# RWKV-7 time mixing inside a transformer stack: two products of a round become one wide product that opens it

## The chip, the cores and the metric

The kernel runs on one core of a Trainium2 chip. The metric is device time in microseconds (us), the median of several runs. Two more kinds of number come from one profiled execution: its own device time, and its span, which reaches from the first to the last instruction that the hardware profiler recorded.

## The reference, cut to what matters

The whole program is a block with neighbourhood attention and a convolution, an MLP, and two layers of SwiGLU halves around a mixer; x is 512 tokens by 1024 channels in fp32. The change touches the mixer of one layer, RWKV-7 time mixing, a recurrence over the tokens in 16 heads of 64 channels:

```python
def step(S, inp):
    r_t, w_t, k_t, v_t, kk_t, b_t = inp
    sa = jnp.einsum('bhij,bhj->bhi', S, -kk_t)
    S = (S * w_t[:, :, None, :] + sa[..., None] * b_t[:, :, None, :]
         + v_t[..., None] * k_t[:, :, None, :])
    y = jnp.einsum('bhij,bhj->bhi', S, r_t)
    return S, y
...
_, y = lax.scan(step, S0, xs)
```

Behind it stand a norm per head, a bonus term, a gate and the product with `w_o`.

## The kernel before, in words

Outside the mixer the kernel streams weight slabs and multiplies them in split precision; there TensorE (PE) is the engine that others wait on. The mixer works on eight **tiles** of 128 channels (two heads each), numbered m = 0 to 7. A tile's 512 tokens are eight chunks of 64. Within a chunk the recurrence becomes matrix products, and one of them needs the inverse of a unit triangular 64x64 matrix. The inverse X (and its transpose XT) is built by doubling: the first matrix comes from a masked product of the keys KK and b; then five levels follow, and level n is three PE jobs, `LYn` (KabT times X), `LXn` and `LTn` (the result put back into X and XT), each followed by an eviction on VectorE (DVE): a mask for LY, an addition for LX and LT.

The mixer's work is a list of **jobs** in a fixed order. `ROUND` (L358) lists the jobs of one round with an offset, so that round m works on tile m (its inverse), on tile m-1 (its state and output) and on m-2 and m+1. PE, DVE and ScalarE (ACT) each walk the same list (`ORDER`), and each takes from it, strictly in order, what is its own; so the order of DVE's evictions is that of the jobs in the list. GpSimd (POOL) prepares the next tile's keys, SyncE (SP) loads them. The jobs that matter here:

- `b0`, `b1` (tile m+1, at the end of a round): the products with b of chunks 0 to 3 and 4 to 7, N=192 columns per matmul. DVE evicts `KabT` (two masks) and `RbT`, ACT copies `bT` once DVE has done `RbT`.
- `X` (tile m+1, the round's last job): KK times b, 64 columns; DVE masks it (L1873) and adds the identity (L1875). `KKT` is KK transposed (a product with the identity), evicted by an ACT copy.
- `WU` (tile m-1): XT times [KKT | Kv], 128 columns; ACT evicts W and U. `MQ`: W times [bT | RbT], 128 columns; DVE evicts M (L1842) and Q (L1843), 128x512 each.
- `C`: chunk states, evicted by ACT (L1438); `S1` to `S6`: the steps from chunk to chunk, which need M and C. `gs`, `gq`, `gr`, `gx`: the norm of tile m-2. At `LY0` in the list ACT also makes `rk_sums` (L1398) and the next tile's `keys`, and at `gq` a square root; both stand ahead of its copy of C.

A matmul has 64 rows; the two heads of a tile lie in the upper and lower half of the partitions, and two matmuls, one per head, make a step (`by_head`, L825). Each is two records on PE, each with a weight load. Jobs in `CROSSED` write each head's result to the other half of the output partitions. `BESIDE` (L362) names pairs of neighbours that PE takes **in turn**, step by step, and `(alone, ones, twos)` says how: so many steps of the first job alone, then so many of each. With `alone` 0, PE waits for what both need before it starts either (`in_turn`, L947). What a job needs stands in `NEEDS` and is waited for in `ready` (L926): for LX0 it is LY0's eviction. A job also waits until the PSUM banks it gets are evicted; a planner gives each job the bank used longest ago (L427) and notes the last job in it (L429):

```python
b = min(range(free_from, 8 - wide), key=lambda b: (max(used[b:b + wide]), b))
BANK[job] = b
BANKS_BEFORE[job] = [in_bank[a] for a in range(b, b + wide) if a in in_bank]
```

Of the kernel before, what the change touches and what calls it, by code (L numbers as in the profile page):

```python
# [37 lines left out]
CH = 64  # L38
# [112 lines left out]
def build(nc, x_in, stream, vec_in, cst_in, spread_in, restart_in, bias_in, mask_in, swa_in,  # L151
          x_out):
    ctx = ExitStack()
    with ctx:
# [3 lines left out]
        def sem(name):  # L158
# [54 lines left out]
            "job_mm", "dve_jobs", "act_jobs", "pe_waited",  # L213
# [70 lines left out]
        made = 0  # L284
# [69 lines left out]
        def state_of(n):  # L354
# [3 lines left out]
        ROUND = [("WU", -1), ("KKT", 0), ("gs", -2), ("LY0", 0), ("gq", -2), ("MQ", -1), ("LX0", 0), ("C", -1), ("LT0", 0), ("S1", -1),  # L358
# [6 lines left out]
        RESULTS = {"WU": ("W", "U"), "MQ": ("M", "Q"), "K0": ("KakT0", "RkT0", "kT0"), "K1": ("KakT1", "RkT1", "kT1"),  # L365
                   "b0": ("KabT0", "RbT0", "bT0"), "b1": ("KabT1", "RbT1", "bT1")}
        CROSSED = ("kT", "bT", "vT", "KKT", "KabT", "X", "KakT", "RkT", "RbT", "MQ", "C", "Yo", "K0", "K1", "b0", "b1")
# [9 lines left out]
        ORDER = [("spread", 0), ("b0", 0), ("b1", 0), ("X", 0)]  # L377
# [56 lines left out]
        def wide_result(part, kind, m):  # L434
# [3 lines left out]
            if kind in ("WU", "MQ"):  # L438
                return ps[:, b:b + 2, :].rearrange("p x (n c) -> p (x n) c", c=128)[:, :, 64 * n:64 * n + 64]
            n = {"R": 0, "K": 1, "k": 2, "b": 2}[part[0]]  # L440
            return ps[:, b:b + 2, 0:384].rearrange("p x (y c) -> p x y c", c=192)[:, :, :, 64 * n:64 * n + 64]

# [183 lines left out]
        def _(pe):  # L626
# [194 lines left out]
            PRODUCTS = {"vT": ("v", None), "KKT": ("KK", None), "X": ("KK", "b"), "Kv": ("KakT", "vT"),  # L821
                        "C": ("kT", "vT", "bT", "U"), "Yo": ("vT", "RkT", "U", "RbT")}
            WIDE = {"WU": ("XT", "KKT", 2), "MQ": ("W", "bT", 2), "K0": ("K", "R", 3), "K1": ("K", "R", 3), "b0": ("b", "R", 3), "b1": ("b", "R", 3)}
# [13 lines left out]
            def rwkv_steps(kind, m):  # L837
# [26 lines left out]
                if kind in WIDE:  # L864
# [53 lines left out]
            def rwkv_pe(begin, end):  # L918
# [7 lines left out]
                def ready(kind, m):  # L926
# [192 lines left out]
        def _(act):  # L1119
# [273 lines left out]
            def rwkv_act_jobs():  # L1393

                for kind, m in ORDER:
# [28 lines left out]
                    for part in results_of(kind):  # L1424
# [3 lines left out]
                        if part == "W":  # L1428
                            inst = nc.scalar.copy(rw("W", m).rearrange("p (n t) -> p n t", t=CH), wide_result(part, kind, m))
# [711 lines left out]
```

## Time and profile before

| | |
|---|---|
| median of 3 runs | 3127.78 us (3124.02 to 3128.66) |
| the profiled execution's own time | 3125.7 us |
| its span | 3123.9 us |
| granted TensorE clock, mean share of full | 0.973 |
| PE busy, share of the span | 95% |
| DVE, ACT, POOL busy | 33%, 30%, 40% |
| the seven rounds of tiles 1 to 7, first WU to last S1 | 197 us of the span |

A busy share is a mean over the whole program; matmuls are pipelined and their ends modelled, so that PE counts as busy for a little longer than it works. In the rounds the question is what each job on PE waits for.

### The profile page before, as it was taken

What the parts mean: (1) busy time and instruction counts of PE and PEld (TensorE: products, weight loads), DVE (VectorE), ACT (ScalarE), POOL (GpSimd) and SP (SyncE); (2) the same over time, 40 slices, a digit from 0 to 9 for tenths busy, and PEclk for the clock granted to TensorE, in tenths of its full rate; (3) what the DMA queues carried; (4) which work ended last, traced back from release to release, by engine and by line L of the source; (5) the groups of instructions that cost most, each with busy time, mean ns of one, the idle gap of its engine ahead of it and who ended that gap; (6) DMA issues with size and microseconds to landing.
All of it is one profiled execution on the core that took longest, in us unless ns stands there. A gap on an engine that the chain in (4) does not pass through costs nothing.

```text
span 3123.9 us, 46089 instructions
## 1 busy us (share of the span) xinstructions
PE 2978.1 (95%) x19278; PEld 2366.0 (76%) x19278; DVE 1032.9 (33%) x1522; ACT 949.1 (30%) x1098; POOL 1263.0 (40%) x443
## 2 busy tenths in 40 slices
PE   7999999999999986999899999999999999999998
PEld 6768778887888864767787788886888867678886
DVE  4441242223212136424553511126211145431213
ACT  3243232222222226532332322223222236432222
POOL 4353334444344441242332344444444446534433
PEclk9999999999999988999999999999999999999999
DMA  4202222222222221341111222222222221112222
GB/s 177 95 28 95 94 81 94 95 95 88 87 94 94 95 81 74 128 162 50 44 48 49 77 98 91 98 94 75 95 87 102 86 85 41 68 68 95 94 94 81
DMA packets 42559, 271.63 MB, mean 87 GB/s; under 512 B 4736, under 2 KB 4864, under 8 KB 12704
## 3 DMA queue, kind: packets, MB, share of 16 engines
q1 hardware_dynamic: 39312, 252.64, 22.5%
q10 hardware_dynamic: 3088, 16.65, 1.4%
q8 instruction: 127, 2.08, 0.3%
q14 instruction: 32, 0.26, 0.0%
HBM read 254.59 MB, written 14.68 MB: 86 GB/s over the span
## 4 chain that ended last, share of the span: by engine, by line
issue 59%; PE 20%; POOL 17%; DVE 3%; DVEq 0%; POOLq 0%; ACT 0%; ACTq 0%
POOL w_lo L522 15%; PE ps L828 7%; PE ps L654 3%; PE ps L656 3%; PE ps L655 3%; POOL ybuf L595 1%; PE ps L741 1%; PE ps L781 1%; PE ps L718 1%; POOL x_res L622 1%; DVE work L1542 0%; PE ps L813 0%; PE ps L800 0%; PE ps L748 0%; DVE work L1625 0%
## 5 line engine op out<-in xcount | busy, mean ns | idle before, releaser
L522 POOL TENSOR_TENSOR w_lo<-w_raw,w_hi 128x2048 fp32r<-128x2048 f32 x220 | 1024.5, 4657 | 1555.3 <-ACT w_hi L1127 1545.8
L654 PE MATMUL ps<-act_hi,w_hi 128*128 128x512 f32 x2240 | 895.8, 400 | 42.8 <-DVE act_lo L1570 23.8
L655 PE MATMUL ps<-act_lo,w_hi 128*128 128x512 f32 x2240 | 889.6, 397 | 0.0
L656 PE MATMUL ps<-act_hi,w_lo 128*128 128x512 f32 x2240 | 888.8, 397 | 0.0
L1127 ACT CAST w_hi<-w_raw 128x2048 fp32r<-128x2048 f32 x219 | 417.3, 1906 | 1040.2 <-PE ps L656 1016.0
L654 PEld LDWEIGHTS ps<-act_hi,w_hi 128*128 128x128 f32 x2240 | 425.2, 190 | 155.2 <-POOL w_lo L522 26.4
L656 PEld LDWEIGHTS ps<-act_hi,w_lo 128*128 128x128 f32 x2240 | 425.5, 190 | 100.4
L655 PEld LDWEIGHTS ps<-act_lo,w_hi 128*128 128x128 f32 x2240 | 425.6, 190 | 99.7 <-issue 1.7
L654 PE MATMUL ps<-hid_hi,w_hi 128*128 128x512 f32 x1184 | 470.2, 397 | 9.4 <-POOL w_lo L522 8.4
L656 PE MATMUL ps<-hid_hi,w_lo 128*128 128x512 f32 x1184 | 467.7, 395 | 0.0
L655 PE MATMUL ps<-hid_lo,w_hi 128*128 128x512 f32 x1120 | 442.5, 395 | 0.0
L654 PEld LDWEIGHTS ps<-hid_hi,w_hi 128*128 128x128 f32 x1184 | 223.3, 189 | 66.7 <-POOL w_lo L522 11.8
L656 PEld LDWEIGHTS ps<-hid_hi,w_lo 128*128 128x128 f32 x1184 | 223.4, 189 | 52.4
L655 PEld LDWEIGHTS ps<-hid_lo,w_hi 128*128 128x128 f32 x1120 | 211.4, 189 | 48.9 <-issue 0.2
L828 PE MATMUL ps<-area 64*64 64x64 f32 (+3 forms) x4256 | 177.6, 246 | 15.9 <-issue 13.0
L828 PEld LDWEIGHTS ps<-area 64*64 64x64 f32 x4256 | 158.7, 140 | 38.3 <-issue 35.1
L1640 DVE TENSOR_TENSOR ps<-ps,scratch 128x1024 f32<-128x1024 f32 x60 | 74.0, 1232 | 308.3 <-PE ps L656 306.0
L1661 DVE TENSOR_TENSOR ps<-ps,work 128x1024 f32<-128x1024 f32 x44 | 54.2, 1233 | 308.7 <-PE ps L656 308.7
L1244 ACT ACTIVATE ps<-ps 128x1024 f32<-128x1024 f32 x44 | 44.3, 1008 | 318.6 <-DVE ps L1640 318.6
L595 POOL TENSOR_SCALAR ybuf<-ybuf,small 128x256 f32<-128x256 f32 x96 | 86.9, 923 | 22.2 <-DVE small L1705 21.2
L1640 DVE TENSOR_TENSOR work<-ps,scratch 128x1024 f32<-128x1024 f32 x52 | 63.7, 1225 | 78.0 <-ACT ps L1244 54.1
L1645 DVE TENSOR_TENSOR x_res<-ps,x_res 128x1024 f32 x20 | 24.5, 1225 | 174.6 <-PE ps L656 174.6
(253 smaller groups left out, 2451.7 us busy)
## 6 DMA issues: line engine op xcount, KB each, us to landing
w_raw<-stream SPq DMA_DIRECT2D x224, 1024.0 KB, 4.8
spill<-work ACTq DMA_DIRECT2D x5, 2048.0 KB, 7.0
scratch<-spill SPq DMA_DIRECT2D x24, 256.0 KB, 4.1
work<-bias_in SPq DMA_DIRECT2D x1, 3072.0 KB, 19.2
work<-spill SPq DMA_DIRECT2D x12, 256.0 KB, 3.3
x_res<-x_in SPq DMA_DIRECT2D x2, 1024.0 KB, 8.4
spill<-area ACTq DMA_DIRECT2D x4, 512.0 KB, 3.2
area<-spill SPq DMA_DIRECT2D x7, 256.0 KB, 5.2
```

Source lines behind the costliest of these rows:

```text
L522: tt(w_lo[:, s, :], w_raw[:, s, :], w_hi[:, s, :].bitcast(F32), ALU.subtract).then_inc(S["lo_made"], 1)
L595: inst = nc.gpsimd.tensor_scalar(p, p, tiny(RECIP, t, 4)[:, h:h + 1], None, ALU.mult)
L622: tt(x[:, k, :], x[:, k, :], work[:, k, :], ALU.add).then_inc(S["x_made"], 1)
L654: mm(out, wh, hi[:, k, :], start=(k == 0) if begin is None else begin, stop=False)
L655: mm(out, wh, lo[:, k, :], start=False, stop=False)
L656: return mm(out, wl, hi[:, k, :], start=False, stop=end)
L718: mm(ps[:, bank, :], c("ones"), cst[:, 0:512], start=True, stop=True)
L828: inst = mm(out[64 - a:128 - a] if crossed else out[a:b], lhs[a:b], rhs[a:b], start=start, stop=stop)
L1127: nc.scalar.copy(w_hi[:, 1 - s, :], w_raw[:, 1 - s, :]).then_inc(S["hi_made"], 1)
L1244: af(banks(0), banks(0), ACT.Silu).then_inc(S["gate_made"], 1)
L1640: return tt(dst, banks(2 * s), rms2, ALU.mult)
L1661: tt(banks(2), banks(2), work[:, 8:10, :], ALU.mult).then_inc(S["prod_made"], 1)
```

## The change

`X` and `KKT` become one job, `XK`: KK times [b | identity], 128 columns, with a copy of the identity put beside the area once so that one access pattern reaches both. It stands in the round of its own tile behind WU, alone; it is no longer taken in turn with WU. Its result lies in two banks; DVE makes X from one half, ACT copies KKT from the other and waits for DVE's X first. LY0 moves behind MQ and is taken in turn with it, LX0 in turn with C, and LT0 stands alone behind S1. The changed planner input gives the jobs other banks.

```diff
-        ROUND = [("WU", -1), ("KKT", 0), ("gs", -2), ("LY0", 0), ("gq", -2), ("MQ", -1), ("LX0", 0), ("C", -1), ("LT0", 0), ("S1", -1),
+        ROUND = [("WU", -1), ("XK", 0), ("gs", -2), ("MQ", -1), ("LY0", 0), ("gq", -2), ("C", -1), ("LX0", 0), ("S1", -1), ("LT0", 0),
...
-                 ("Kv", 0), ("LX3", 0), ("LT3", 0), ("LY4", 0), ("b0", 1), ("y", -1), ("sq", -1), ("LT4", 0), ("b1", 1), ("X", 1)]
-        BESIDE = {("WU", "KKT"): (0, 1, 1), ("MQ", "LX0"): (4, 1, 2), ("C", "LT0"): (0, 1, 1), ("LY1", "Yo"): (0, 2, 1),
+                 ("Kv", 0), ("LX3", 0), ("LT3", 0), ("LY4", 0), ("b0", 1), ("y", -1), ("sq", -1), ("LT4", 0), ("b1", 1)]
+        BESIDE = {("MQ", "LY0"): (4, 1, 2), ("C", "LX0"): (0, 1, 1), ("LY1", "Yo"): (0, 2, 1),
...
-        ORDER = [("spread", 0), ("b0", 0), ("b1", 0), ("X", 0)]
+        ORDER = [("spread", 0), ("b0", 0), ("b1", 0)]
...
-            WIDE = {"WU": ("XT", "KKT", 2), "MQ": ("W", "bT", 2), "K0": ("K", "R", 3), "K1": ("K", "R", 3), "b0": ("b", "R", 3), "b1": ("b", "R", 3)}
+            WIDE = {"WU": ("XT", "KKT", 2), "XK": ("KK", "b", 2), "MQ": ("W", "bT", 2), "K0": ("K", "R", 3), "K1": ("K", "R", 3), "b0": ("b", "R", 3), "b1": ("b", "R", 3)}
...
+                        if kind == "XK":
+                            rhs = beside_eye(chunk(rw("b", m), n))
...
+                        elif part == "KKT":
+                            act.wait_ge(S["dve_jobs"], OUT["X", m][1])
+                            inst = nc.scalar.copy(chunks_of(rw("KKT", m)), wide_result(part, kind, m))
...
+                    if kind == "XK":
+                        tt(chunks(rw("X", m)), wide_result("X", kind, m), mask("first"), ALU.mult)
+                        dve.drain()
+                        tt(chunks(rw("X", m)), chunks(rw("X", m)), mask("eye"), ALU.add).then_inc(S["dve_jobs"], 1)
+                        continue
```

On PE, the opening of tile 7's round stands before as follows; rows with 64x64 behind the 64x192 of b1 are X, 64x128 are WU and later MQ, `cst,area` is KKT, L847 is gs, 64x32 is LY0 and, from `work`, LX0.

```order
L828 MATMUL ps<-area 64x192 x2
L828 MATMUL ps<-area 64x64 x16
L828 MATMUL ps<-area 64x128 [waits dve_jobs,act_jobs]
L828 MATMUL ps<-area 64x128
L828 MATMUL ps<-cst,area 64x64 x2
...
L847 MATMUL ps<-cst,work 128x2 [waits gn_sq]
L847 MATMUL ps<-cst,work 128x2 x3
L828 MATMUL ps<-area 64x32 [waits dve_jobs]
L828 MATMUL ps<-area 64x32 x15
L828 MATMUL ps<-area 64x128 [waits act_jobs]
...
L828 MATMUL ps<-area 64x64 [waits act_jobs]
L828 MATMUL ps<-area 64x64 x3
L828 MATMUL ps<-area,work 64x32 x2
```

In the changed program, at the same place (L839 is the old L828, L858 the old L847):

```order
L839 MATMUL ps<-area 64x192 x2
L839 MATMUL ps<-area 64x128 [waits dve_jobs]
L839 MATMUL ps<-area 64x128 x31
L858 MATMUL ps<-cst,work 128x2 [waits gn_sq]
L858 MATMUL ps<-cst,work 128x2 x3
L839 MATMUL ps<-area 64x128 [waits dve_jobs,act_jobs]
L839 MATMUL ps<-area 64x128 x7
L839 MATMUL ps<-area 64x128 [waits dve_jobs]
...
L839 MATMUL ps<-area 64x64 [waits act_jobs,dve_jobs]
L839 MATMUL ps<-area 64x64 x3
L839 MATMUL ps<-work,area 64x32 x2
```

The X rows are gone, WU and XK are one run of 32 wide matmuls (16 each), LY0 has moved into MQ, and the first matmul of C, which waited for ACT alone, now waits for DVE too, since LX0 is taken in turn with it. Behind that piece S1 and then a lone LT0 follow.

On DVE, the evictions at the same place before: X (two rows), gs, LY0's mask, M and Q, LX0, LT0, S1.

```order
L1873 TENSOR_TENSOR area<-ps,cst 128x512
L1875 TENSOR_TENSOR area<-area,cst 128x512
L1834 TENSOR_SCALAR ybuf<-ps 128x8
L1880 TENSOR_TENSOR work<-ps,cst 128x128x2
L1842 TENSOR_TENSOR area<-area,ps 128x512
L1843 TENSOR_TENSOR area<-area,ps 128x512
L1883 TENSOR_TENSOR area<-ps,area 128x128x2
L1886 TENSOR_TENSOR area<-ps,area 128x128x2
L1838 TENSOR_TENSOR area<-ps,area 128x64
```

And now, with L1866 and L1868 for X, L1862 and L1863 for M and Q, L1901 for LY0's mask, L1904 for LX0, L1858 for S1, L1907 for LT0:

```order
L1866 TENSOR_TENSOR area<-ps,cst 128x512
L1868 TENSOR_TENSOR area<-area,cst 128x512
L1854 TENSOR_SCALAR ybuf<-ps 128x8
L1862 TENSOR_TENSOR area<-area,ps 128x512
L1863 TENSOR_TENSOR area<-area,ps 128x512
L1901 TENSOR_TENSOR work<-ps,cst 128x128x2
L1904 TENSOR_TENSOR area<-ps,area 128x128x2
L1858 TENSOR_TENSOR area<-ps,area 128x64
L1907 TENSOR_TENSOR area<-ps,area 128x128x2
```

LY0's mask has moved from ahead of M and Q to behind them, and S1 from behind LT0 to ahead of it.

## Rows read from the trace of the kernel before

**Rows 1.** Page, busy us (share of the span) and instructions of the engines.
```profile
PE 2978.1 (95%) x19278; PEld 2366.0 (76%) x19278; DVE 1032.9 (33%) x1522; ACT 949.1 (30%) x1098; POOL 1263.0 (40%) x443
```

**Rows 2.** Windows, rounds 1 to 7: span, busy us (x) per engine, clock, DMA, GB/s.
```profile
1445.90:1643.00 197.10, 179.49 (x5733) 159.10 (x5728) 108.98 (x261) 77.38 (x132) 70.31 (x58) 0.98 0.14 44
```

**Rows 3.** Waits of PE: rounds 1 to 7, opening of tile 1, opening of tile 7.
```profile
PE ps L828 <- issue: 15.6, 23, 1.7
...
PE ps L828 <- issue: 3.0, 3, 1.4
...
PE ps L828 <- issue: 1.3, 1, 1.3
```

**Rows 4.** DMA queue of PE's instructions, rounds 1 to 7: packets, MB, share.
```profile
q8 instruction: 46, 0.75, 1.6%
```

**Rows 5.** Windows, tile 4: between two waits, and the second wait.
```profile
1547.90:1551.56 3.66, 2.92 (x125) 2.72 (x125) 2.27 (x6) 3.22 (x5) 1.22 (x2) 1.00 0.02 4
1551.56:1552.78 1.22, 0.31 (x3) 0.12 (x1) 0.16 (x1) 0.46 (x1) 1.22 (x2) 1.00 0.00 0
```

**Rows 6.** Timeline of PE, opening of tile 7: start, us, instruction, count [idle before].
```profile
1632.42 1.10 PE L828 MATMUL ps<-area 64*64 64x64 f32 x32
...
1633.59 0.33 PE L828 MATMUL ps<-area 64*64 64x128 f32 x2
...
1635.48 1.05 PE L847 MATMUL ps<-cst,work 128*128 128x2 f32 x8
1636.51 2.06 PE L828 MATMUL ps<-area 64*64 64x32 f32 x50
1638.26 0.30 PE L828 MATMUL ps<-work,area 64*64 64x32 f32 x4
...
1639.15 0.24 PE L828 MATMUL ps<-area 64*64 64x64 f32 x1
```

**Rows 7.** Timeline of DVE, opening of tile 7.
```profile
1632.87 0.41 DVE L1886 TENSOR_TENSOR area<-ps,area 128x256 f32<-128x256 f32 x1
...
1634.96 0.68 DVE L1873 TENSOR_TENSOR area<-ps,cst 128x512 f32<-128x512 f32 x1
1635.72 0.69 DVE L1875 TENSOR_TENSOR area<-area,cst 128x512 f32<-128x512 f32 x1
...
1639.37 0.69 DVE L1842 TENSOR_TENSOR area<-area,ps 128x512 f32<-128x512 f32 x1 [1.28 <-PE ps L828]
1639.98 0.68 DVE L1843 TENSOR_TENSOR area<-area,ps 128x512 f32<-128x512 f32 x1
1640.58 0.42 DVE L1883 TENSOR_TENSOR area<-ps,area 128x256 f32<-128x256 f32 x1
```

**Rows 8.** Timeline of ACT, opening of tile 6, from LY0's end to the copy of C.
```profile
1608.24 0.40 ACT L1398 ACTIVATE ybuf<-cst,vecs 128x128 f32<-128x128 f32 x1 [1.34 <-PE ps L828]
...
1609.97 1.28 ACT L1414 ACT_TABLE_LOAD   x1
...
1611.99 0.56 ACT L1438 COPY area<-ps 128x512 f32<-128x512 f32 x1
```

**Rows 9.** Timeline of PE and of DVE, tile 6: S1, and the scan.
```profile
1612.66 0.85 PE L828 MATMUL ps<-area 64*64 64x64 f32 x26 [0.82 <-issue]
...
1612.29 1.52 DVE L1779 TENSOR_TENSOR_SCAN ybuf<-ybuf,scratch 128x512 f32<-128x512 f32 x1
```

**Rows 10.** Windows: half of MQ alone, all of MQ alone.
```profile
1637.38:1638.26 0.88, 0.88 (x28) 0.76 (x22) 0.43 (x1) 0.59 (x2) 0.00 (x0) 1.00 0.00 0
1676.44:1678.23 1.79, 1.79 (x33) 1.79 (x34) 0.00 (x0) 0.13 (x1) 0.00 (x0) 1.00 0.00 0
```

**Rows 11.** Timeline of ACT, b0's bT for tile 7; window of LT4 with b1.
```profile
1632.51 0.37 ACT L1434 COPY area<-ps 128x256 f32<-128x256 f32 x1 [4.49 <-DVE area L1852]
...
1630.96:1632.42 1.46, 1.46 (x55) 1.39 (x50) 1.09 (x4) 0.00 (x0) 0.00 (x0) 1.00 0.15 51
```

**Rows 12.** Windows, tile 5: a stretch at the lower clock.
```profile
1575.33:1578.75 3.42, 3.19 (x70) 3.19 (x72) 0.42 (x1) 2.49 (x4) 0.71 (x1) 0.50 0.03 9
```

More of the change, by code:

```diff
@@ L437, in wide_result @@
             n = results_of(kind).index(part)
-            if kind in ("WU", "MQ"):
+            if kind in ("WU", "MQ", "XK"):
                 return ps[:, b:b + 2, :].rearrange("p x (n c) -> p (x n) c", c=128)[:, :, 64 * n:64 * n + 64]
@@ L441, in wide_result, with chunks_of @@
             return ps[:, b:b + 2, 0:384].rearrange("p x (y c) -> p x y c", c=192)[:, :, :, 64 * n:64 * n + 64]
+        def chunks_of(tile):
+            return tile.rearrange("p (n t) -> p n t", t=CH)
         def half_tile(part, m):
@@ L870, in rwkv_steps @@
                         at = BANK[kind, m] + n // per_bank, width * (n % per_bank)
-                        rhs = rw_side_by_side(beside, m, count)[:, :, 64 * (first + n):64 * (first + n) + 64]
+                        if kind == "XK":
+                            rhs = beside_eye(chunk(rw("b", m), n))
+                        else:
+                            rhs = rw_side_by_side(beside, m, count)[:, :, 64 * (first + n):64 * (first + n) + 64]
                         yield by_head(ps[:, at[0], at[1]:at[1] + width], chunk(rw(name, m), first + n), rhs, crossed=kind in CROSSED)
@@ L935, in ready @@
                         pe.wait_ge(S["prep_done"], m + 1)
+                    if kind == "XK":
+                        made("eye_beside", 1)
                     if kind == "vT":
@@ L1428, in rwkv_act_jobs @@
                         if part == "W":
-                            inst = nc.scalar.copy(rw("W", m).rearrange("p (n t) -> p n t", t=CH), wide_result(part, kind, m))
+                            inst = nc.scalar.copy(chunks_of(rw("W", m)), wide_result(part, kind, m))
                         elif part == "U":
                             inst = af(rw("U", m).rearrange("p (n t) -> p n t", t=CH), wide_result(part, kind, m), ACT.Copy, scale=-1.0)
+                        elif part == "KKT":
+                            act.wait_ge(S["dve_jobs"], OUT["X", m][1])
+                            inst = nc.scalar.copy(chunks_of(rw("KKT", m)), wide_result(part, kind, m))
                         elif kind in RESULTS:
@@ L1804, in rwkv_dve_jobs @@
                 dve.wait_ge(S["v_spilled"], 64)
+                copy(eye_beside, c("eye")).then_inc(S["eye_beside"], 1)
                 for kind, m in ORDER[1:]:
@@ L1844, in rwkv_dve_jobs @@
                         continue
+                    if kind == "XK":
+                        tt(chunks(rw("X", m)), wide_result("X", kind, m), mask("first"), ALU.mult)
+                        dve.drain()
+                        tt(chunks(rw("X", m)), chunks(rw("X", m)), mask("eye"), ALU.add).then_inc(S["dve_jobs"], 1)
+                        continue
                     if kind in RESULTS:
@@ L1871, in rwkv_dve_jobs @@
                         inst = tt(kkc, kkc, p, ALU.mult)
-                    elif kind == "X":
-                        tt(chunks(rw("X", m)), chunks(p), mask("first"), ALU.mult)
-                        dve.drain()
-                        inst = tt(chunks(rw("X", m)), chunks(rw("X", m)), mask("eye"), ALU.add)
                     elif kind[:2] == "LY":
```

12 lines of the change are left out of this document (8 added, 4 removed).

## The prediction, on record before the changed kernel ran

> **What bounds the kernel now.** I first read the page: PE is busy for 95% of the span, DVE, ACT and POOL for 30 to 40% [rows 1]. Outside the mixer nothing is changed, so the question is only how long the seven rounds take in which tile m's inverse and tile m-1's state run together. The windows view gives them 197.1 us, with PE busy in 179.5 [rows 2]: whatever lengthens PE's list there lengthens the program, because DVE, ACT and POOL have slack over the round and the slabs behind it wait for the mixer. The view of PE's waits shows almost only "issue", 15.6 us in 23 waits [rows 3]. Two different things hide under that name.
>
> One is S1 waiting for ACT's copy of C: in tile 6 the copy ends at 1611.99 + 0.56 = 1612.55 and S1 starts at 1612.66 after 0.82 idle [rows 8, 9]. The whole of tile 7's 1.3 is of this kind, longer by half a microsecond because ACT casts a weight slab there [rows 3]. Seven of these make about 7 x 0.85 = 6 us.
>
> The other is PE standing still in the middle of a job. In tile 4 it stops for 1.22 us; up to it from the end of the stop before, it ran some 125 matmuls and 125 weight loads [rows 5]. The queue that brings PE's instructions moved 46 packets of 0.75 / 46 = 16 KB in these rounds [rows 4], one for some 250 of the 11,461 matmuls and loads of [rows 2]. I read these stops as PE waiting for its next packet of instructions: 15.6 - 6 = 9.5 us in all. The openings (WU to LY1) hold 13.2 us of "issue" in seven windows, of which the first and the last are shown [rows 3]; without the S1 waits some 7 of the 9.5 us.
>
> **The opening of a round before, from tile 7's clean one** [rows 6]. WU 1633.59; gs 1635.48, that is 1.89 us for WU and KKT in turn; LY0 1636.51, 1.03 for gs; LX0 1638.26. The row of 50 matmuls is LY0 (32) and the half of MQ that runs alone; the half takes 0.88 [rows 10], so LY0 takes 0.87 and MQ starts at 1637.38. C starts at 1639.15, 1.77 after MQ. S1 follows LY0's end by ACT's list: from L1398, some 0.1 after LY0's end, over `keys`, a table load of 1.28 and the affine to the copy of C, to S1: 1612.66 - 1608.24 = 4.42 [rows 8, 9]. LY0 occupies 1.06 (0.87 and the overlap with the next job), so S1 stands 1.89 + 1.03 + 1.06 + 0.1 + 4.42 = 8.5 us behind WU. LY1 follows S1.
>
> **The change part by part, per tile.**
>
> *X off PE's end of round.* Its 1.10 us are gone [rows 6]. But WU needs LT4's eviction, which ends at 1632.87 + 0.41 = 1633.28 [rows 7], 0.86 after X began; WU began at 1633.59. Without X, PE waits there: WU comes at most 0.2 earlier, I take -0.15. Bounds: 0 and -0.2.
>
> *WU and XK apart.* MQ, as wide and with as many matmuls, takes 1.79 alone at full clock [rows 10], so I take 1.75 each with a little overlap at the seam, 3.5 against 1.89: +1.6. The lower bound takes XK at the pace of a 64-column job, 1.10 [rows 6]: +1.0. At this point the Trainium skill's page "TensorEngine Tiling (Array Packing)", section "Tiling Modes", says that different tiles of the array can load weights and multiply in parallel; WU writes straight and XK crossed, so by that rule alone XK could run beside WU and the term would be near 0, the sum 11 us lower. The row says less: LY0 (straight) lasts 1.06 and MQ (crossed) begins 0.87 after it, so a job behind another overlaps by 0.2 [rows 6, 10]; only jobs taken in turn share the array. I keep +1.6.
>
> *LY0 no longer alone:* -0.87. It is taken in turn with MQ's second half, as LX0 was. X must be ready by then: two DVE operations from 0.15 behind XK, 1634.96 to 1636.41 or 1.45 [rows 7], against gs (1.03) and half of MQ (0.88). That fits by some 0.3 us: X costs nothing as long as gs stands between. In tile 1 it doesn't, and MQ waits there some 0.7.
>
> *The wait in front of C.* This is the new stall. C is taken in turn with LX0, so PE waits for LY0's mask before C's first matmul. On DVE that mask stands behind M and Q. M starts at 1639.37, 1.99 after MQ began, Q ends at 1640.66, and the operation behind it (now the mask, as long as the one of LX0 there, 0.42) ends at 1641.00 [rows 7]; add 0.12 for the semaphore and C starts 3.74 behind MQ where it was 1.77: **+1.97**. Before, LT0 stood beside C, which needed only the mask made long before M and Q. Bounds: 1.3 (Q alone behind MQ's end) to 2.1. Behind the stalled matmul on PE stand S1 and the whole chain of the round.
>
> *C to S1.* S1 now waits for both ways at once: LY0 ends 2.0 behind MQ's start, ACT's list adds 0.1 + 4.42: 6.5; by PE, 3.74 + 2.0 for C beside its partner + 0.8 for the copy: 6.55. Before: 5.6 - 0.87 = 4.7 behind MQ. So of the 1.97, S1 feels 1.97 - 0.15 = 1.8.
>
> *LT0 alone* between S1 and LY1, as LY0 was: +0.9.
>
> Sum per tile, LY1 behind WU: +1.6 - 0.87 + 1.97 - 0.15 + 0.9 = **+3.5**, in seven tiles **+24.3**, with the X term -1.0.
>
> *LY1's mask* now stands behind LT0's eviction and the scan, 1.2 to 1.5 us [rows 9], both begun when LY1 begins; LX1, some 2.0 later, may wait 0.1 to 0.3: +1.0 in all.
>
> *Banks.* By the planner's rule, b1 of tiles 4 and 7 now gets a bank in which b0 of the same tile lies (b0(7) on 1 and 2, b1(7) on 0 and 1); in the other tiles, and before, it doesn't. Then LT4, taken in turn with b1, waits for b0's evictions, the last of which is bT's copy, ending at 1632.88, where it started at 1630.96 [rows 11]. LT4 then takes up to 1.3 of the pair's 1.46, its eviction 0.41 and 0.2 of latencies: WU at 1635.0 instead of 1633.59, +1.4, twice: **+2.8**.
>
> *Instruction packets.* Each tile has 64 matmuls and loads fewer, and the opening has 3.5 us more for nearly the same list, with long waits in it. A packet that came late inside it before will mostly be there. Of the 7 us I take back 5.5; bounds 0 and 9.5.
>
> *Cover.* ACT's copy of KKT now waits for X; its reader is the next round's WU, 25 us later. POOL and SP follow the scan, now some 1.2 us later against LY1; `b0` needs them only at the round's end.
>
> **Sum against the profiled execution:** 24.3 - 1.0 + 1.0 + 2.8 - 5.5 = +21.6, so 3125.7 + 21.6 = 3147.3. The median of the runs is 2.1 above the profiled execution: 3149.4. I forecast **3148.5**.
>
> **The rivals.**
>
> *A, the instruction stops stay* (chance 0.17): then nothing is given back, +27, 3154. For it: the same 250 matmuls and loads per packet in the dense pairs behind LY1. Against it: the stops sit where PE's list runs without a wait. The Trainium skill's page "Runtime: NRT & Kernel Launch", section "Instruction fetch mechanics", calls the fetch at a block's boundary mostly hidden; by it the stops would be something else and there would be nothing to give back either, 3154 as well. The trace, with 1.22 us of standing still and no engine waited for, speaks against "hidden".
>
> *B, the lower clock* (0.09): more idle time at the opening may bring the granted clock down to 0.50 (1.2 GHz) as in tile 5, where a stop of the kind above preceded it [rows 12]. Such a stretch is 3.4 us and loses at most half, 1.7; one in each opening, +12: 3160. Against it: waits of 0.82 to 1.3 in each round left it at 1.00.
>
> *C, XK cheap and the stops gone* (0.1): XK at +1.0 or nearly hidden (the rule of the tiling page) and 9.5 instead of 5.5 given back: 4 to 7 us and 4 less, 3138.
>
> *D, the other side* (0.03): what binds the opening is the number of matmuls on PE, and M and Q are out of DVE's way when LY0 ends. Then 32 matmul records of 33 ns (1.06 / 32, LY0) fewer per tile count, 8 x 1.06 = -8.5: 3119. It decides if DVE has done Q by LY0's end; [rows 7] put Q's end 1.3 us behind MQ's. Before, the X chain held LY0 hardly at all: X ends at 1636.41, LY0 starts at 1636.51.
>
> *E, no difference* (0.02): the waits later in the round shrink by as much; no view shows such waits, save the 2.5 us of stops outside the openings.
>
> **How the numbers follow.** The forecast has 0.59. The range reaches from C's to near B's: 3137 to 3160; what is left out is D, E and the ends of B and C, some 0.15. What a measurement here can tell from no change is about 0.2%, 6 us. Faster 0.03 (D), same 0.03 (E and the edge of C), slower 0.94.
>
> **What would show it.** In the changed profile: WU to gs 3.5 us; PE idle about 1 us ahead of each WU, with LT4's eviction ending it; PE idle 1.7 to 2.0 ahead of C, ended by DVE's mask behind Q; LT0 alone; S1 near 11 and LY1 near 12.4 us behind WU; LT4 of tiles 3 and 6 late by 2 us; fewer "issue" stops in the openings. The prediction is wrong if C starts before Q is made, if XK overlaps WU, or if a round is not longer by 2 us at least.

## The result, and the profile after

The changed kernel takes 3148.93 us (median of 15 runs, 3134.42 to 3159.93), the kernel before 3128.69 in the runs beside it (15, 3124.02 to 3138.27). The ratio is 1.0066, 95% interval 1.0052 to 1.0080: slower by some 20 us. The profiled execution took 3150.6 us, its span is 3148.8.

First the page's busy row, which answers to [rows 1]. TensorE (PE) is as busy as before in share; it has 256 matmuls fewer.

```profile
PE 2991.4 (95%) x19022; PEld 2376.4 (75%) x19022; DVE 1031.5 (33%) x1523; ACT 948.9 (30%) x1098; POOL 1263.6 (40%) x443
```

Then the windows view. The columns are those of [rows 2], and the first row answers to it: rounds 1 to 7, in both kernels from the first WU to the last LY1. The second row is one clean opening, tile 3's, from WU to LY1. The third is a stretch in tile 1.

```profile
1445.30:1668.10 222.80, 194.02 (x5525) 170.39 (x5525) 108.74 (x261) 76.90 (x132) 70.39 (x58) 0.93 0.12 39
1518.85:1530.80 11.95, 9.37 (x266) 8.90 (x267) 5.28 (x12) 7.70 (x13) 2.55 (x2) 1.00 0.19 67
1465.90:1486.38 20.48, 20.48 (x328) 17.07 (x326) 6.06 (x16) 1.76 (x4) 3.68 (x3) 0.50 0.06 15
```

The rounds take 222.8 us instead of 197.1, and their mean clock is 0.93 instead of 0.98. The third row is at 0.50, the lower of the two levels of the granted clock (1.2 and 2.4 GHz). Where PE stands still in them is in its waits, the view of [rows 3] (engine, line, what ended the wait: us in all, times, longest; "issue" is time in which PE waited for nothing that the profile shows):

```profile
PE ps L839 <- DVE work L1901: 12.6, 7, 1.8
PE ps L839 <- ACT area L1457: 5.8, 7, 1.2
PE ps L839 <- DVE area L1907: 3.8, 7, 0.8
PE ps L839 <- DVE work L1910: 3.7, 2, 1.9
PE ps L839 <- issue: 1.4, 1, 1.4
PE ps L839 <- DVE area L1868: 0.8, 1, 0.8
```

Each line is one step of the change. L1901 is LY0's mask on VectorE (DVE): seven waits of 1.8 us ahead of C. L1457 is the copy of C on ScalarE (ACT), ahead of S1: before, the same waits were hidden under "issue", and 5.8 us is close to the 6 that the prediction put them at. L1907 is LT4's addition, ahead of WU. L1910 stands ahead of LT4 in two tiles (the banks). L1868 is X in tile 1. And "issue" fell from 15.6 us (5.9 of them S1's waits) to 1.4; the queue of PE's instructions (packets, MB, share, as in [rows 4]) has two packets fewer:

```profile
q8 instruction: 44, 0.72, 1.3%
```

PE's timeline through tile 3's opening, in the columns of [rows 6]:

```profile
1518.85 3.34 PE L839 MATMUL ps<-area 64*64 64x128 f32 x64 [0.84 <-DVE area L1907]
1522.12 1.05 PE L858 MATMUL ps<-cst,work 128*128 128x2 f32 x8
1523.11 1.96 PE L839 MATMUL ps<-area 64*64 64x128 f32 x64
...
1526.88 0.27 PE L839 MATMUL ps<-area 64*64 64x64 f32 x2 [1.81 <-DVE work L1901]
...
1529.73 0.33 PE L839 MATMUL ps<-area 64*64 64x64 f32 x4 [0.77 <-ACT area L1457]
1529.93 1.12 PE L839 MATMUL ps<-area,work 64*64 64x32 f32 x32
1530.86 0.96 PE L839 MATMUL ps<-area 64*64 64x32 f32 x50
```

The first row is WU and XK (64 matmuls); gs follows 3.27 us behind WU's start, where it was 1.89. MQ begins at 1523.11; the reader can take C at 1526.88, S1 at 1529.73, LT0 alone at 1529.93, LY1 at 1530.86: 8.0, 10.9, 11.1 and 12.0 us behind WU. DVE says why C waits (the columns of [rows 7]):

```profile
1525.12 0.69 DVE L1862 TENSOR_TENSOR area<-area,ps 128x512 f32<-128x512 f32 x1 [1.34 <-PE ps L839]
1525.72 0.68 DVE L1863 TENSOR_TENSOR area<-area,ps 128x512 f32<-128x512 f32 x1
1526.32 0.42 DVE L1901 TENSOR_TENSOR work<-ps,cst 128x256 f32<-128x256 f32 x1
```

M, Q and then the mask, which ends at 1526.74; C follows 0.14 later. Behind it PE's last row of C and ACT's list reach S1 together:

```profile
1528.69 0.28 PE L839 MATMUL ps<-area 64*64 64x64 f32 x3
...
1528.36 0.71 ACT L1433 ACTIVATE work<-work,vecs 128x512 f32<-128x512 f32 x1
1529.00 0.59 ACT L1457 COPY area<-ps 128x512 f32<-128x512 f32 x1
```

C ends on PE at 1528.97, the operation ahead of ACT's copy of C at 1529.07.

### The profile page after: what moved, and what is told of

It reads as the page before. It is cut to its first block, busy times and chain, and to the rows that moved or that the text cites. A ratio compares the mean times of both kernels' runs of the same rounds, so it can differ in the third digit from the quotient of the medians.

```text
span 3148.8 us, 45586 instructions
## 1 busy us (share of the span) xinstructions
PE 2991.4 (95%) x19022; PEld 2376.4 (75%) x19022; DVE 1031.5 (33%) x1523; ACT 948.9 (30%) x1098; POOL 1263.6 (40%) x443
## 4 chain that ended last, share of the span: by engine, by line
issue 58%; PE 20%; POOL 17%; DVE 3%; ACT 1%; DVEq 0%; POOLq 0%; ACTq 0%
POOL w_lo L533 15%; PE ps L839 6%; PE ps L665 3%; PE ps L667 3%; PE ps L666 3%; POOL ybuf L606 1%; PE ps L752 1%; PE ps L792 1%; PE ps L729 1%; POOL x_res L633 1%; DVE work L1561 0%; PE ps L824 0%; PE ps L811 0%; PE ps L759 0%; DVE work L1644 0%
## 5 line engine op out<-in xcount | busy, mean ns | idle before, releaser
L665 PEld LDWEIGHTS ps<-hid_hi,w_hi 128*128 128x128 f32 x1184 | 223.2, 189 | 67.4 <-POOL w_lo L533 11.9
L839 PE MATMUL ps<-area 64*64 64x64 f32 (+3 forms) x4256 | 181.1, 252 | 29.1 <-DVE work L1901 13.3
L839 PEld LDWEIGHTS ps<-area 64*64 64x64 f32 x4256 | 161.3, 142 | 54.8 <-issue 53.1
```

The costliest lines, as they stand in the source:

```text
L665: mm(out, wh, hi[:, k, :], start=(k == 0) if begin is None else begin, stop=False)
L839: inst = mm(out[64 - a:128 - a] if crossed else out[a:b], lhs[a:b], rhs[a:b], start=start, stop=stop)
```

## The experiments

Times are medians, "beside" is the kernel before, run beside the edited one. A tile's opening is told as WU to S1 and WU to LY1, read from PE's timeline.

**Wait for Q, added to the kernel before.** This is the stall alone, without the new order or the wide product.

```diff
-        NEEDS = {..., "C": ("U", "kT1", "vT", "bT1"), ...
+        NEEDS = {..., "C": ("U", "kT1", "vT", "bT1", "Q"), ...
```

> The kernel before with one wait added: C also waits until DVE has made Q. Nothing else moves. Theory: C starts some 1.6 us later and S1 some 1.4 us later in seven tiles, 10 us; but PE's stops for instruction packets shrink by 5 to 8 us, since the packet arrives in the wait: 3131 to 3136, and the profile shows fewer stops inside jobs of the openings. Rival 1: the stops stay and the waits add up in full, about 3139. Rival 2: the wait is hidden behind ACT's list, 3128.

Measured: 3132.05 us (10 runs), beside 3130.26, ratio 1.0013 (1.0000 to 1.0025). S1 came about 10.2 us behind WU instead of 8.5. PE's timeline shows the new wait ahead of C in tile 3:

```profile
1518.71 0.27 PE L828 MATMUL ps<-area 64*64 64x64 f32 x2 [1.54 <-issue]
```

Seven of these are 10.8 us, and the kernel lost 2 to 4 (0 to 8 by the interval). The rows show some 4 of the 11 coming back: without them, and without 0.9 us in which LY0 waits for X in tile 1, the rounds' "issue" (16.7 us) holds 5.0 us of stops, where there were 8.8. The rest is not in the rows. These ten runs had a mean granted clock of 0.9739 against 0.9714 beside them, and the estimate at the end of this section puts the edit at some 9 us at equal clock. So the wait is paid back in part; the stall by itself doesn't make the 20 us.

**C alone.** The change with C's turns with LX0 taken away, so that C needn't wait for the mask.

```diff
-        BESIDE = {("MQ", "LY0"): (4, 1, 2), ("C", "LX0"): (0, 1, 1), ("LY1", "Yo"): (0, 2, 1),
+        BESIDE = {("MQ", "LY0"): (4, 1, 2), ("LY1", "Yo"): (0, 2, 1),
```

> The changed kernel with one edit: C and LX0 are no longer taken in turn, C starts at once and LX0 follows it alone. Theory: S1 is held twice, by PE (C behind LY0's mask) and by ACT's list (keys, square root, then the copy of C, 4.5 us behind LY0's end). So the 1.97 us wait ahead of C goes, but S1 stays near 6.5 us behind MQ's first matmul, with a longer wait of about 1.8 us ahead of it, and the time stays within 4 us of the changed kernel's 3149. Rival: the wait ahead of C is the price by itself; S1 and LY1 come 1.8 us earlier in each of seven tiles, about 3136.

Measured: 3145.79 us (4 runs), ratio 1.0051 (1.0033 to 1.0068). The wait for the mask is gone from the opening (12.6 to 0.2 us). Part of it went into LX0, which PE now does behind C and not beside it, and the wait for ACT's copy of C has grown from 5.8 to 10.5 us:

```profile
PE ps L839 <- ACT area L1457: 10.5, 6, 2.1
```

S1 stands 10.82 us behind WU, 10.88 in the changed kernel. So it is held by ACT's list too, where the copy of C stands behind the sums, the keys and the square root. ACT's list was not moved with the mask's hold left in place.

**Both holds lifted.** C alone, and ACT's sums, keys and square root behind its copy of C.

```diff
-        ROUND = [..., ("LY0", 0), ("gq", -2), ("C", -1), ("LX0", 0), ("S1", -1), ("LT0", 0),
+        ROUND = [..., ("LY0", 0), ("C", -1), ("LX0", 0), ("gq", -2), ("S1", -1), ("LT0", 0),
...
-                    if kind == "LY0":
-                        act.wait_ge(S["job_mm"], JOB[kind, m])
+                    if kind == "LX0":
+                        act.wait_ge(S["job_mm"], JOB["LY0", m])
```

> The changed kernel with C issued alone (LX0 after it) and with ScalarE's decay sums, keys and gq of a round written behind its copy of C. My theory: in the changed kernel S1 is held from two sides, by TensorE's wait ahead of C and by ScalarE's list, where the copy of C stands behind the other copies; with C alone nothing was gained because the second hold stayed (S1 10.82 us behind WU there, 10.88 in the changed kernel). With both lifted S1 should start some 9.1 us behind WU, about 1.8 us a tile earlier, 7 x 1.8 = 12 us, so 3149 - 12 = about 3136 us. Rival: ScalarE's list is not what holds S1 (the chain through LY0's mask on VectorE is); then S1 stays at 10.8 and the time at about 3146.

Measured: 3136.45 us (10 runs), beside 3131.30, ratio 1.0021 (1.0008 to 1.0034). S1 is at 8.96, LY1 at 10.01. On ACT in tile 3, the copy of C now comes first, with the sums behind it:

```profile
1519.80 0.58 ACT L1457 COPY area<-ps 128x512 f32<-128x512 f32 x1 [2.61 <-PE ps L839]
1520.28 0.40 ACT L1414 ACTIVATE ybuf<-cst,vecs 128x128 f32<-128x128 f32 x1
```

S1 starts at 1520.63, 8.96 behind WU. The theory's 3136 is met: by the medians the order around C (the mask behind Q, and ACT's list) is worth 12.5 of the 20 us. The rows show less. LY1 comes 1.95 us earlier in a tile, 13.7 in seven, but then LX1 waits for LY1's mask behind a longer scan on DVE and stands 3.23 us behind LY1 instead of 2.27 in six tiles, which takes some 6 back:

```profile
PE ps L839 <- DVE work L1901: 5.0, 5, 1.1
```

**WU and XK in turn.**

```diff
-        BESIDE = {("MQ", "LY0"): (4, 1, 2), ("C", "LX0"): (0, 1, 1), ("LY1", "Yo"): (0, 2, 1),
+        BESIDE = {("WU", "XK"): (0, 1, 1), ("MQ", "LY0"): (4, 1, 2), ("C", "LX0"): (0, 1, 1), ("LY1", "Yo"): (0, 2, 1),
```

> The changed kernel with one edit: WU and XK are taken in turn, step by step, as WU and KKT were. Theory: jobs share the array only when taken in turn; WU and XK together take about 1.9 us instead of 3.3, 1.4 us less in each of seven tiles, about 3139. Rival: neighbours on different quarters of the array overlap anyway and wide jobs are bound by their columns; WU to gs stays near 3.3 us and the time near 3149.

Measured: 3143.73 us (6 runs), ratio 1.0036 (1.0011 to 1.0061). The same 64 matmuls, in tile 4:

```profile
1546.43 1.98 PE L839 MATMUL ps<-area 64*64 64x128 f32 x64 [0.51 <-DVE area L1907]
1548.33 1.05 PE L858 MATMUL ps<-cst,work 128*128 128x2 f32 x8
```

1.90 us from WU to gs instead of 3.27, and WU to LY1 10.6 instead of 12.0. Of 7 x 1.36 = 9.5 us the medians show 5, halfway between the theory's 3139 and the rival's 3149, and the intervals of the two kernels overlap. Its six runs had the lowest mean clock of all, 0.9700, and its profile 0.91 in the rounds, with "issue" of 3.6 us. That the jobs share PE when taken in turn is shown by the rows; that the time follows in full only by the estimate at equal clock below.

**The old order with the wide product.** One part of the change alone.

```diff
+        ROUND = [("WU", -1), ("XK", 0), ("gs", -2), ("LY0", 0), ("gq", -2), ("MQ", -1), ("LX0", 0), ("C", -1), ("LT0", 0), ("S1", -1),
...
+        BESIDE = {("MQ", "LX0"): (4, 1, 2), ("C", "LT0"): (0, 1, 1), ("LY1", "Yo"): (0, 2, 1),
```

> One part of the change alone: KKT and X are one wide product XK that opens the round behind WU, but the order behind it is the one of before (LY0 after gs, MQ beside LX0, C beside LT0, then S1). My theory puts the most of the loss on the order (LY0 behind MQ, C behind LY0's mask: about 2 of 3.5 us a tile) and 1.4 us a tile on WU and XK being issued one after the other. So WU to gs should take 3.3 us (1.89 before), no wait stands ahead of C, and the time is about 3129 + 7 x 1.4 = 3139, less what the instruction stops give back: 3135 to 3140. Rival: the wide product itself is what costs (its double copy on VectorE keeps LY0 waiting), and the time stays at 3145 or above.

Measured: 3144.09 us (6 runs, 3133.15 to 3153.0), ratio 1.0050 (1.0027 to 1.0073); the profiled run was its fastest, 3133. In tile 2:

```profile
1478.54 3.34 PE L839 MATMUL ps<-area 64*64 64x128 f32 x64 [0.84 <-DVE area L1907]
1481.81 1.05 PE L858 MATMUL ps<-cst,work 128*128 128x2 f32 x8
1483.48 2.06 PE L839 MATMUL ps<-area 64*64 64x32 f32 x50 [0.62 <-issue]
```

LY0 stands right behind gs here and waits 0.62 for X on DVE, so the part costs 1.38 + 0.62 = 2.0 us a tile (LY1 at 10.83; 8.85 in an unstopped tile before). The theory had given this part too little, 1.4: its band was 3135 to 3140, the rival's 3145 and above, and the median is between them. By the ratios this part alone is 13 to 15 us (8 to 23 by the interval), as seven times 2.0 would be. With the 12.5 for the order around C that is more than the 20: the parts don't add up, since each leaves another number of stops (some 6 us here).

**Another bank for b0.** The changed kernel, with the planner made to give b0 of tiles 3 and 6 its second choice.

```diff
-            b = min(range(free_from, 8 - wide), key=lambda b: (max(used[b:b + wide]), b))
+            second = job in (("b0", 3), ("b0", 6))
+            b = sorted(range(free_from, 8 - wide), key=lambda b: (max(used[b:b + wide]), b))[second]
```

> The changed kernel, only with the second-best bank for b0 of tiles 3 and 6 in the planner's choice, after which b1 of tiles 4 and 7 no longer gets a bank in which b0 of the same tile has just been written. My theory (a term of the prediction, 1.4 us each): the wait of some 1.95 us ahead of LT4 in those two tiles goes, b0 to WU falls from 5.1 to 3.5 us there as in the other tiles, and the time by some 3 us, to about 3146. Rival: the wait moves to another job on the moved bank (5.1 us stays or turns up elsewhere): no difference.

Measured: 3143.94 us (10 runs), ratio 1.0049 (1.0030 to 1.0068); 5 us under the changed kernel, with intervals that overlap. In the changed kernel the two rows at tile 4's b1 were, on PE and on ACT:

```profile
1550.48 0.25 PE L839 MATMUL ps<-area,work 64*64 64x32 f32 x2 [1.84 <-DVE work L1910]
...
1549.85 0.37 ACT L1453 COPY area<-ps 128x256 f32<-128x256 f32 x1 [4.55 <-DVE area L1877]
```

The view names y's addition on DVE, which ended last; the program waits for b0's results, of which ACT's copy of bT ends at 1550.22. With the other bank the wait on that line is gone from PE's waits in the rounds (L1902 is the mask there, L1458 the copy of C, L1908 LT4; nothing stands for y):

```profile
PE ps L840 <- DVE work L1902: 12.6, 7, 1.8
PE ps L840 <- ACT area L1458: 5.8, 7, 1.2
PE ps L840 <- DVE area L1908: 4.9, 7, 0.8
PE ps L840 <- issue: 2.5, 4, 1.4
```

b0 to WU is 3.71 and 3.66 us in tiles 4 and 7 instead of 5.33 and 5.27: the bank's wait is shown. As a wait on a bank it didn't turn up elsewhere, but in this profile WU to gs took 3.80 to 4.07 us in tiles 3 to 5, where it was 3.27, and "issue" is 2.5 us instead of 1.4, so part of the gain went again.

**A denser middle.** One more matmul of 256 columns into an unused part of the bank ahead of each LX2 and LT2, against the idea that the thin jobs there bring the clock down. It adds work whose result nobody reads.

```diff
+                    if kind in ("LX2", "LT2"):
+                        mm(ps[:, BANK[kind, m], 256:512], c("ones"), cst[:, 0:256], start=True, stop=True)
```

> The changed kernel with one dummy matmul (128 rows, 256 columns, into unused columns of the job's own bank) ahead of each LX2 and LT2; the output is not touched. They cost about 0.53 us each, 8.5 us in all. Theory: the low-clock stretches of the changed kernel begin in the thin stretch spread, S5, LX2, LT2, which the change does not touch, and are a matter of phase; with the dummies the clock stays at 1.00 from the first WU to the last S1, 8 to 11 us come back, and the time is 3145 to 3151 with less spread between runs. Rival: the clock falls because of the new waits in the openings; the low stretches stay and the time is about 3157.

Measured: 3159.96 us (4 runs), ratio 1.0088 (1.0055 to 1.0121). The lower clock was there as before, in tile 1 as long as in the changed kernel, and once more in tile 4:

```profile
1465.80:1486.30 20.50, 20.50 (x326) 17.44 (x324) 5.33 (x15) 1.40 (x3) 3.66 (x3) 0.50 0.05 14
```

That idea fell. The time is near the rival's, which does not show the rival's cause: the four runs lie between 3149 and 3168 us, and the added matmuls have a cost of their own (8.5 us by the expectation).

**The same kernels again.** A second profile each of the changed kernel and of the one before, with nothing edited.

> The changed kernel again, unchanged, for a second profile. In the first one TensorE had the lower of its clocks for 20.5, 6.8 and 3.4 us in tiles 1, 4 and 7 of the rounds, some 11 us of time by my reckoning, and next to no instruction stops (3.4 us). If the lower clock belongs to the order of the instructions, it returns in the same tiles and for as long; if it comes from one execution to the next (the 15 times lie between 3134 and 3160), it lies elsewhere or lasts otherwise, and the profiled time moves with it. The openings (11.96 us from WU to LY1) and the stops should be the same in both.

> The kernel before again, unchanged, for a second profile. The two profiles of the changed kernel had the same openings and the same stops, and differed by 17 us at the lower clock and 11 us of time. If the stops belong to the order of the instructions, they stand here again at the same jobs, some 12 us in all (19 steps), and the rounds differ from the first profile (187.7 us from the first WU to the last) only by the lower clock, at about 0.42 us for each microsecond at it. Rival: the stops move or shrink from one execution to the next; then what the change gives back of them can't be read from one profile.

Measured: 3139.51 us for the changed kernel (3150.6 in the first profile), 3130.06 for the one before (3125.7). The rounds in the windows view, the changed kernel's first and, behind it, in a second fence, the one before:

```profile
1438.30:1653.95 215.65, 186.01 (x5525) 164.15 (x5526) 108.58 (x261) 76.89 (x132) 70.33 (x58) 0.97 0.13 40
```

```profile
1443.15:1645.70 202.55, 186.03 (x5729) 165.70 (x5723) 108.37 (x260) 77.73 (x132) 70.30 (x58) 0.94 0.14 43
1494.30:1507.90 13.60, 13.60 (x234) 12.03 (x234) 3.34 (x8) 0.58 (x1) 5.22 (x5) 0.50 0.36 119
```

In the changed kernel the openings are those of the first profile (WU to LY1 11.96 to 12.01 in tiles 2 to 6), and so are the stops ("issue" 1.6 us in the rounds). In the kernel before the sum of "issue" is the same (15.5 us in 22 waits, against [rows 3]), but the stops lie elsewhere: WU to gs takes 1.90 us in tile 3, where it was 3.85, and 3.75 in tile 6, where it was 2.75. So in this pair the stops agree in their sum and not in their places. What differs besides is the clock. At 0.50 (1.2 GHz) the rounds spent 30.7 and then 13.7 us in the changed kernel, 6.8 and then 23.9 us in the one before. The differences, 17 us each, go with 7.2 and 5.5 us of the rounds: some 0.3 to 0.4 us lost for each at the lower clock.

**A rearranged order.** The wide product kept, and each loss above taken away: WU and XK in turn, LY0's result ahead of M's and Q's on DVE, C beside LX0 only after four of its steps, LT0 ahead of S1, ACT's sums behind, and no bank just written in the opening.

```diff
+        ROUND = [("WU", -1), ("XK", 0), ("gs", -2), ("LY0", 0), ("MQ", -1), ("C", -1), ("LX0", 0), ("LT0", 0), ("gq", -2), ("S1", -1),
...
+        BESIDE = {("WU", "XK"): (0, 1, 1), ("LY0", "MQ"): (4, 1, 2), ("C", "LX0"): (4, 1, 2), ("LY1", "Yo"): (0, 2, 1),
...
+            b = min((b for b in range(free_from, 8 - wide) if ({"b1": "b0", "XK": "b1"}.get(job[0]), job[1]) not in (in_bank.get(b), in_bank.get(b + 1))),
...
+                def behind(wide, narrow):
+                    ready(*wide)
+                    one, two = rwkv_steps(*wide), rwkv_steps(*narrow)
+                    for n in range(4):
+                        next(one)
+                    ready(*narrow)
+                    for n in range(4):
+                        for k in range(2):
+                            inst = next(two)
+                        if n == 3:
+                            inst.then_inc(S["job_mm"], 1)
+                        inst = next(one)
+                    inst.then_inc(S["job_mm"], 1)
```

> The wide product kept, with the losses that the changed kernel showed taken away one by one: WU and XK issued in turn, LY0's result taken by VectorE ahead of those of M and Q, C beside LX0 with four of C's matmuls ahead, LT0 ahead of S1, ScalarE's sums and keys behind LY0's level, and no bank of the round's opening that has just been written. By the rows WU to LY1 should then take 8.1 to 8.3 us (11.96 in the changed kernel, 9.3 to 10.1 mostly in the kernel before): 3122 to 3128 us, if the stops and the lower clock stay as in the kernel before. Rival: the wide product is no gain even so, since VectorE's chain (X and keys in one go, then LY0) and not TensorE's issue sets the opening: 3132 or above.

Measured: 3121.90 us (10 runs, 3117.0 to 3134.93), beside 3131.30, ratio 0.9974 (0.9959 to 0.9989). It beats both kernels; how much each edit gives, and whether the same order without the wide product would do as well, was not run. Tile 7's opening:

```profile
1639.06 1.98 PE L840 MATMUL ps<-area 64*64 64x128 f32 x64 [0.99 <-DVE area L1925]
1640.97 1.05 PE L859 MATMUL ps<-cst,work 128*128 128x2 f32 x8
1641.95 2.95 PE L840 MATMUL ps<-area 64*64 64x128 f32 x98
...
1645.65 1.10 PE L840 MATMUL ps<-area,work 64*64 64x32 f32 x32
```

From gs on PE runs without a wait; LT0 is the last row, S1 stands 7.52 and LY1 7.76 us behind WU, which is under the 8.1 expected. But in tiles 3, 4 and 5 LY1 came at 9.6 to 10.4: the stops are back, 12.7 us of "issue" in the rounds:

```profile
PE ps L840 <- issue: 12.7, 15, 1.5
PE ps L840 <- DVE area L1925: 6.0, 6, 1.0
```

The same kernel was profiled a second time:

> The rearranged kernel again, unchanged, for a second profile. The first was its slowest but one (3132.9, the median 3121.9) and showed 23.9 us at the lower clock in the rounds and 14.7 us of stops. If the lower clock is what the executions differ by, a profile near 3122 shows about 10 us less lost to it (some 5 us at the lower clock), with the same openings and the same stops. Rival: the stops differ, and the clock is the same.

It took 3128.60 us, with the same clean openings (7.74 to 7.76 in tiles 1, 2, 6 and 7), much the same stops (11.9 us of "issue" in the rounds), and 17 us at the lower clock against 24. So the clock differs here too, but this is not a run near the median of 3122, and 4 to 5 us for 7 at the lower clock is more than in the pairs above and more than half the speed can cost. What else differs stays open.

**The bonus product behind b1.** The rearranged order with one job moved into PE's wait ahead of WU, and the planner told to keep off banks just written where it can.

```diff
-                 ("S4", -1), ..., ("LT2", 0), ("bonus", 0), ("S6", -1), ...
+                 ("S4", -1), ..., ("LT2", 0), ("S6", -1), ..., ("LT4", 0), ("b1", 1), ("bonus", 0)]
```

> The rearranged kernel with the bonus product of the round moved from the middle to behind b1, where TensorE waits about 1.06 us ahead of WU for the copy of b0. My theory: the product fills that wait, WU starts when it did, and the middle of the round is shorter by the product's own time, about 1 us a tile: 5 to 7 us under the rearranged kernel without it. Rival: what stands there delays WU by as much as it saves in the middle, or the middle is set by VectorE: same time as the rearranged kernel within 3 us.

Measured: 3123.97 us (10 runs), ratio 0.9972 (0.9958 to 0.9986): the same as the rearranged order. The rounds without trouble fell from 29.1 to 28.1 us, as the theory has it, but a new wait stands ahead of WU in tiles 3, 6 and 7, where by the planner's list XK, taken in turn with WU, got a bank of b1:

```profile
PE ps L844 <- DVE work L1934: 6.4, 3, 2.1
...
1504.27 0.99 PE L844 MATMUL ps<-area 64*64 64x128 f32 x28 [2.12 <-DVE work L1934]
...
1503.64 0.37 ACT L1475 COPY area<-ps 128x256 f32<-128x256 f32 x1 [1.52 <-DVE area L1899]
```

The view names the product's eviction, which ended last (1504.15); what XK's bank needs is ACT's copy of b1's bT, which ends at 1504.01, here in tile 3. Of seven times 1 us gained, 6.4 went into this.

**The clock of all runs.** The record has the mean granted clock of every run over its whole span. Within the 15 runs of the changed kernel the time falls by 3.3 us for each 0.001 of mean clock, almost on a line (correlation -0.97); within 56 runs of the kernel before by 2.3 (-0.81). So most of the scatter is the clock. The last column is an estimate: the mean time of each kernel's runs, moved to a mean clock of 0.9715 by 2.45 us for each 0.001, the slope within all kernels together (0.001 of the span is 6.3 us at 0.50, so some 0.4 us for each, as in the pairs of profiles above). It is good to some 2 us, to 3 where there are four to six runs.

| kernel | runs | mean clock | median us | at 0.9715 |
|---|---|---|---|---|
| before, all runs listed | 56 | 0.9715 | 3130.6 | 3129.9 |
| changed | 15 | 0.9711 | 3148.9 | 3149.3 |
| before, C waits for Q | 10 | 0.9739 | 3132.1 | 3139.0 |
| C alone | 4 | 0.9705 | 3145.8 | 3143.8 |
| both holds lifted | 10 | 0.9717 | 3136.5 | 3137.1 |
| WU and XK in turn | 6 | 0.9700 | 3143.7 | 3139.7 |
| old order, wide product | 6 | 0.9710 | 3144.1 | 3142.4 |
| another bank | 10 | 0.9721 | 3143.9 | 3145.3 |
| denser middle | 4 | 0.9732 | 3160.0 | 3163.6 |
| rearranged | 10 | 0.9723 | 3121.9 | 3126.5 |
| bonus moved | 10 | 0.9720 | 3124.0 | 3122.9 |

At equal clock the change costs 19 us, the wait for Q 9, and WU and XK in turn give back 9.6 of the 9.5 us that the rows show; the rearranged order gains 3 us and not 9. Whether an edit moves the mean clock itself, or its runs fell so, is open.

## Why the prediction was right

Forecast 3148.5 us, measured 3148.93. The openings, the waits and what ends each were forecast nearly row by row. That the number is met to half a microsecond is luck: the median's own interval is 16 to 25 us above the kernel before, and the sum of +21.6 holds three terms that are off, the opening (2.3 too high), LY1's mask (1.3 too low) and the instruction stops (1.9 too little given back).

- *X off the round's end*, -0.15 a tile: b0 to WU is 3.66 us instead of 3.82 in the five tiles without the bank's wait. PE waits ahead of WU for LT4, 0.84 us; forecast about 1.
- *WU and XK apart*, +1.6 a tile: measured 3.27 - 1.89 = +1.38. The term was sized by MQ's length alone, 3.5 for both; two such jobs together take 3.27. The Trainium skill's page "TensorEngine Tiling (Array Packing)", section "Tiling Modes", says that different tiles can load weights and multiply in parallel. The trace shows that where the jobs are taken in turn (1.90 us in the experiment), and little of it where one is issued behind the other (3.27).
- *The wait ahead of C*, +1.97: C stands 8.03 - 4.25 = 3.78 us behind MQ, forecast 3.74. The wait is 1.8 us, ended by LY0's mask behind M and Q, as said.
- *C to S1*: S1 at 10.9, forecast near 11. That two ways hold it at once was shown by lifting the mask's (10.82) and both (8.96), and by the rows, where both end within 0.1 us.
- *LT0 alone*, +0.9: LY1 stands 0.92 behind it.
- *The opening in all*, +3.5 a tile: 11.96, against 8.85 in a tile before without a stop (tile 3 of the second profile), so +3.1, and 7 x 3.1 = 22 where 24.3 stood; the 0.2 a tile at XK is over half of the difference.
- *LY1's mask*, +1.0 in all: LX1 stands 2.27 us behind LY1 in tiles 1 to 6, where it stood 1.89 behind it in tiles without a stop: +0.38 each, 2.3.
- *Banks*, +2.8: b0 to WU 5.27 instead of the kernel before's 3.82 in tiles 4 and 7: 1.45 each, 2.9.
- *Instruction stops*, -5.5: mis-sized. Before, "issue" was 15.6, of it 5.9 S1's waits for ACT's copy of C. Another 0.9 is LY0 waiting for X in tile 1 (X ends on DVE at 1448.55, LY0 starts at 1448.65), which the prediction took for a stop. The rest, 8.8, became 1.4. So 7.4 us were given back, in the stops outside the openings too. The bounds, 0 and 9.5, held it. Rival A is out. The Trainium skill's page "Runtime: NRT & Kernel Launch", section "Instruction fetch mechanics", calls the cost of such a fetch mostly hidden. In the kernel before it was so for most packets and not for all: eleven stops of 0.3 us or more for 46 packets, 8.3 us of the 197.
- *The lower clock*, 0 in the sum and rival B at 0.09. In the first profile it stood at 0.50 for 30.7 us in the rounds against 6.8 before, 24 x 0.3 to 0.4 = 7 to 10 us; in the second pair it was 13.7 against 23.9. Over all runs the mean clocks are 0.9711 and 0.9715, about 1 us, so B is out as a cost of this change. In the changed kernel's two profiles the stretches also lie 20 us and more behind WU and not in the openings. B's mechanism is not refuted by that: with C alone, where S1 waits 1.67 us, five of the seven stretches at 0.50 begin 10.5 to 12.4 us behind WU, in that wait or up to 1.1 us behind it.

The terms as measured are 22 - 0.8 + 2.3 + 2.9 - 7.4 = +19, as at equal clock; the medians say +20. The rounds alone, with about as much lower clock on both sides, say 215.65 (13.7 us of it) against (197.10 + 202.55) / 2 = 199.8 (15.4 us of it): +16. The 3 us by which the terms are above that are not traced.

Rival C is out since XK cost 1.38, although most of the stops did go. Rival D's other side was met only in the rearranged order, where LY0's mask runs ahead of M and Q; other edits came with it, so that D's reason is the cause is not shown.

## What to carry to other kernels

Before two jobs trade places in a list that several engines walk in order, write out the list of the engine that evicts them: a large part of the loss here was not in the products but in a mask that came to stand behind two evictions of 0.69 us, and in a copy behind ACT's other work, and lifting the first alone moved S1 by 0.06 us. A product made wide saves instructions, but issued alone it loses the sharing of the array that it has when taken in turn with its neighbour. And every change of the list hands out the banks anew, so the waits on just-written banks have to be looked for each time (2.9 us here, 6.4 in the last experiment). A wait in a stream of small matmuls gives part of itself back in stops (some 4 of 11 us), and a gain can be taken back the same way. A difference of a few microseconds has also to be read beside the mean clock of its runs: the wait for Q looked like 2 to 4 us and was nearer 9.

## What was not expected of the hardware

The stops of PE's instruction stream go with the pace of the round. Where the shortest round took over 31 us, "issue" in the rounds was small: 1.4 us with both holds lifted (31.05 us) and in the changed kernel (32.0), 3.6 with WU and XK in turn (31.2), at most 4.2 in the others. At 30.8 us (the wait for Q, the old order) 5 to 6 us of stops were left. Where it took 28 to 30 us it was large: 8.8 in the kernel before without S1's waits and the one for X (30.25), 12.7 in the rearranged order (29.2), 7.8 with the bonus moved (28.1).

That these stops are waits for packets of instructions, which the prediction only argued, the traces show by their timing. The record of the instruction queue says when each 16 KB packet was through. In the kernel before, all eleven stops of 0.3 us or more in the rounds under "issue", S1's waits and the one for X left out, end 1.27 to 1.56 us behind the end of a packet; in its second profile all nine, 1.24 to 1.49; in the second profile of the rearranged order all sixteen, 1.23 to 1.56. Nor did two packets begin less than 3.2 us apart in the rounds of any profile here. This goes with a queue that needs a minimum time for a packet, but no run changed the packets alone, so that the pace decides how many stops stay is argued and not shown.

The clock fell without PE having stood still. Ahead of the stretch at 0.50 that began at 1575.13 in the changed kernel, PE was busy for all of the last 7 us at 1.00, mostly with thin matmuls of 32 and 64 columns, and it stayed busy through the stretch:

```profile
1568.00:1575.13 7.13, 7.13 (x211) 5.73 (x206) 4.80 (x13) 1.33 (x3) 3.63 (x5) 1.00 0.02 5
1575.13:1581.95 6.82, 6.82 (x96) 5.32 (x96) 1.67 (x4) 0.59 (x1) 4.85 (x4) 0.50 0.09 21
```

In tile 1 a stop of 1.45 us came ahead of it, as in [rows 12], and the clock then stayed at 0.50 for 20.5 us with PE busy throughout. What brings it down and back up stays open: a longer wait in the opening goes with it in one order (C alone), and neither a denser middle nor a shorter opening took it away.
